# Value products that stream 128 columns instead of 64, and a one-column Exp ahead of each attention

**Trace summary.** How to read it: one execution, slowest core, us unless ns; L and a number is a source line. 1 busy time by engine, 2 the same in 40 slices (tenths; PEclk the granted TensorE clock), 3 DMA queues, 4 the chain that set the end, 5 groups by cost and what they waited for, 6 DMA issues and landing times.

```text
span 2133.4 us, 26695 instructions
## 1 busy us (share of the span) xinstructions
PE 1928.6 (90%) x9633; PEld 1470.7 (69%) x9634; DVE 1234.5 (58%) x1475; ACT 1082.9 (51%) x1482; POOL 162.5 (8%) x262
## 2 busy tenths in 40 slices
PE   4778899989999989999979999999899998989891
PEld 3456677768888868766767666657777676767671
DVE  3754645553433252333444655658878787878784
ACT  3755633433333233433324545558677777767771
POOL 3010000021000050141001000000000000000001
PEclk9979985589999989855858999999999999999996
DMA  8947640049444444210127777779999999999982
GB/s 274 333 160 223 216 136 10 1 124 332 128 126 122 121 125 137 82 30 31 41 79 219 237 234 238 228 241 352 336 320 334 322 330 326 339 324 322 324 309 102
DMA packets 204805, 440.90 MB, mean 207 GB/s; under 512 B 16648, under 2 KB 36160, under 8 KB 204672
## 3 DMA queue, kind: packets, MB, share of 16 engines
q1 hardware_dynamic: 188928, 394.31, 55.5%
q0 software_dynamic: 15744, 44.73, 6.6%
HBM read 413.69 MB, written 25.30 MB: 206 GB/s over the span
## 4 chain that ended last, share of the span: by engine, by line
PE 79%; DVE 9%; ACT 6%; issue 3%; DMA 2%; POOL 0%; SPq 0%; ACTq 0%; DVEq 0%; POOLq 0%
PE ps L511 21%; PE ps L512 19%; PE ps L513 19%; PE ps L949 4%; PE ps L981 3%; PE ps L1199 2%; PE ps L959 2%; DVE wlo L484 2%; ACT whi L480 2%; DMA rawb<-in_mod_w 2%; ACT whi L456 2%; DVE wlo L461 2%; PE ps L1217 1%; PE ps L1162 1%; DVE h L1728 1%
## 5 line engine op out<-in xcount | busy, mean ns | idle before, releaser
L461 DVE TENSOR_TENSOR wlo<-rawb,whi 128x1024 fp32r<-128x1024 f32 x224 | 270.9, 1229 | 346.9 <-ACT whi L456 345.7
L484 DVE TENSOR_TENSOR wlo<-rawb,whi 128x1024 fp32r<-128x1024 f32 x288 | 347.9, 1223 | 166.2 <-ACT whi L480 164.4
L456 ACT ACTIVATE whi<-rawb 128x1024 fp32r<-128x1024 f32 x224 | 232.0, 1055 | 353.8 <-PE ps L513 320.0
L480 ACT ACTIVATE whi<-rawb 128x1024 fp32r<-128x1024 f32 x288 | 303.9, 1061 | 154.0 <-PE ps L513 78.2
L511 PE MATMUL ps<-whi,eT_hi 128*128 128x512 f32 (+1 forms) x768 | 312.7, 407 | 36.2 <-issue 27.0
L484 DVE TENSOR_TENSOR wlo<-rawx,whi 128x1024 fp32r<-128x1024 f32 x240 | 289.5, 1223 | 90.0 <-ACT whi L480 88.7
L480 ACT ACTIVATE whi<-rawx 128x1024 fp32r<-128x1024 f32 x240 | 252.6, 1061 | 109.7 <-PE ps L513 52.7
L512 PE MATMUL ps<-wlo,eT_hi 128*128 128x512 f32 (+1 forms) x768 | 295.1, 384 | 0.0
L513 PE MATMUL ps<-whi,eT_lo 128*128 128x512 f32 (+1 forms) x768 | 293.3, 382 | 0.0
L511 PE MATMUL ps<-whi,hT_hi 128*128 128x512 f32 (+1 forms) x672 | 261.2, 389 | 20.0 <-DVE wlo L461 17.0
L512 PE MATMUL ps<-wlo,hT_hi 128*128 128x512 f32 (+1 forms) x672 | 257.1, 383 | 0.0
(11 more groups left out here) (296 smaller groups left out, 2404.4 us busy)
## 6 DMA issues: line engine op xcount, KB each, us to landing
rawb<-in_od_moe_w_gu SPq DMA_DIRECT2D x192, 512.0 KB, 5.6
rawx<-in_od_moe_w_gu SPq DMA_DIRECT2D x160, 512.0 KB, 5.7
rawb<-in_mod_w SPq DMA_DIRECT2D x96, 512.0 KB, 5.3
rawb<-in_od_moe_w_down SPq DMA_DIRECT2D x96, 512.0 KB, 5.1
rawx<-in_od_moe_w_down SPq DMA_DIRECT2D x80, 512.0 KB, 4.8
rawb<-in_ev_ffn_w_gu SPq DMA_DIRECT2D x44, 512.0 KB, 3.7
rawb<-in_od_w_qkv SPq DMA_DIRECT2D x24, 512.0 KB, 3.7
rawb<-in_ev_w_in SPq DMA_DIRECT2D x22, 512.0 KB, 3.7
```

What stands on the lines that cost most here:

```text
L456: nc.scalar.activation(whi[:, r, :], rawb[:, s, :], ACT.Copy).then_inc(hi_done, 1)
L461: nc.vector.tensor_tensor(wlo[:, r, :], rawb[:, s, :], whi[:, r, :].bitcast(F32), ALU.subtract).then_inc(lo_done, 1)
L480: nc.scalar.activation(whi[:, moe_slot(i), :], moe_raw(j), ACT.Copy).then_inc(hi_done, 1)
L484: nc.vector.tensor_tensor(wlo[:, moe_slot(i), :], moe_raw(i % EB), whi[:, moe_slot(i), :].bitcast(F32), ALU.subtract).then_inc(lo_done, 1)
```

**Starting point.**

| what | value |
|---|---|
| median of three runs | 2131.32 us |
| the profiled execution: its own time / its span | 2135.14 us / 2133.4 us |
| TensorE matmul busy | 1928.6 us (90%) |
| VectorE / ScalarE busy | 1234.5 us (58%) / 1082.9 us (51%) |
| mean granted TensorE clock | 0.883 |
| chain that ended last: PE, DVE, ACT | 79%, 9%, 6% |

**Reference program.**

```python
# attention of a latent tile: context keys and local keys in one softmax
p = _softmax_sink(jnp.concatenate([s_ctx, s_loc], axis=-1), sink_b).astype(v.dtype)
o = (jnp.einsum('bngrqk,bkgd->bnqgrd', p[..., :Lc], cv)
     + jnp.einsum('bngrqk,bnkgd->bnqgrd', p[..., Lc:], vb))
...
# retention, one chunk of 128 rows
att = jnp.einsum('bhqd,bhkd->bhqk', qc, kc) * dmask
o = jnp.einsum('bhqk,bhkv->bhqv', att, vc) + jnp.einsum('bhqd,bhdv->bhqv', qc * q_dec, S)
S = S * chunk_dec + jnp.einsum('bhkd,bhkv->bhdv', kc * k_dec, vc)
```

**Change tried.** The value product of a head takes the columns of both heads of a pair (in the first attention, of both key/value heads) as its moving operand and writes 128 columns of PSUM; the final division picks the 64 columns of each head that belong to it. In the retention a product takes the values (or the state) of its head and the next one and writes 128 columns; the 64 columns of the next head are written again when that head's turn comes. Two one-column Exps are added on ScalarE, after the retention's last Silu and after the norm ahead of the second attention's dense projection.

```diff
--- before.py
+++ after.py
@@ -963,22 +963,20 @@
                 def values(n):
                     i, t, u = unit(n)
                     g, m = u0 + n, m0 + 3 * i + t
-                    head = 2 * i + u
                     pe.wait_ge(at_ptev, g + 1)
                     if m == 0:
                         pe.wait_ge(gn_c, T)
                     if u == 0 and m >= 2:
                         pe.wait_ge(at_done, m - 1)
                     if lay == 0:
-                        o = DH * (head // 4)
-                        vs = [proj[:, 0, O_VA + o:O_VA + o + DH]] if t == 0 else \
-                             [cv0[:, o:o + DH]] + [proj[:, c, O_VA + o:O_VA + o + DH] for c in (1, 2)]
+                        vs = [proj[:, 0, O_VA:O_VA + A_KV]] if t == 0 else \
+                             [cv0[:, :]] + [proj[:, c, O_VA:O_VA + A_KV] for c in (1, 2)]
                     else:
-                        o = DH * head
-                        vs = [proj[:, 0, 2 * C_W + o:2 * C_W + o + DH]] if t == 0 else \
-                             [cv1[:, o:o + DH]] + [proj[:, c, 2 * C_W + o:2 * C_W + o + DH] for c in (1, 2)]
+                        o = P * i
+                        vs = [proj[:, 0, 2 * C_W + o:2 * C_W + o + P]] if t == 0 else \
+                             [cv1[:, o:o + P]] + [proj[:, c, 2 * C_W + o:2 * C_W + o + P] for c in (1, 2)]
                     for c, v in enumerate(vs):
-                        mm = nc.tensor.matmul(ps[:, 6 + m % 2, DH * u:DH * (u + 1)], s_pT[:, g % 2, c * P:(c + 1) * P],
+                        mm = nc.tensor.matmul(ps[:, 6 + m % 2, P * u:P * (u + 1)], s_pT[:, g % 2, c * P:(c + 1) * P],
                                               v, start=(c == 0), stop=(c == len(vs) - 1))
                     if u == 1:
                         mm.then_inc(at_o, 1)
@@ -1005,9 +1003,10 @@
                 for z, t in enumerate((0, 1, 0, 2)):
                     for head in range(8):
                         i, u = head // 2, head % 2
-                        mm = nc.tensor.matmul(ps[DH * u:DH * (u + 1), 4 + z, i * DH:(i + 1) * DH],
+                        w = 2 if i < 3 else 1
+                        mm = nc.tensor.matmul(ps[DH * u:DH * (u + 1), 4 + z, i * DH:(i + w) * DH],
                                               kd[:, z, head * DH:(head + 1) * DH],
-                                              proj0[:, t, O_VR + head * DH:O_VR + (head + 1) * DH], start=True, stop=True)
+                                              proj0[:, t, O_VR + head * DH:O_VR + (head + w) * DH], start=True, stop=True)
                     mm.then_inc(u_ps, 1)
 
                 def turn(i):
@@ -1041,17 +1040,18 @@
                         pe.wait_ge(ss_v, 2)
                     if u == 0:
                         pe.wait_ge(r_qd, i + 1)
+                    w, ws = 2 if j < 7 else 1, 2 if i < 3 else 1
                     for t in range(T):
-                        o = ps[:, 5 + t, DH * j:DH * (j + 1)]
+                        o, os_ = ps[:, 5 + t, DH * j:DH * (j + w)], ps[:, 5 + t, DH * j:DH * (j + ws)]
                         mm = nc.tensor.matmul(o, rat[:, j % 2, t * P:(t + 1) * P],
-                                              proj0[:, t, O_VR + DH * j:O_VR + DH * (j + 1)], start=True, stop=(t == 0))
+                                              proj0[:, t, O_VR + DH * j:O_VR + DH * (j + w)], start=True, stop=(t == 0))
                         if t:
                             sf, sb_ = (S0, SS) if t == 1 else (SS, S0)
                             c = (t - 1) * P
                             if t == 1 and j:
                                 pe.wait_ge(r_o, j)
-                            nc.tensor.matmul(o, rqd[r, i % 2, 0, c:c + P], sf[r, 0, i, :], start=False, stop=False)
-                            mm = nc.tensor.matmul(o, rqd[r, i % 2, 1, c:c + P], sb_[r, 1, i, :], start=False, stop=True)
+                            nc.tensor.matmul(os_, rqd[r, i % 2, 0, c:c + P], sf[r, 0, i:i + ws, :], start=False, stop=False)
+                            mm = nc.tensor.matmul(os_, rqd[r, i % 2, 1, c:c + P], sb_[r, 1, i:i + ws, :], start=False, stop=True)
                     mm.then_inc(r_o, 1)
 
                 turn(0)
@@ -1494,6 +1494,7 @@
                     nc.scalar.activation(rkT[:, i % 2, :], ps[:, 1, 0:T * P], ACT.Copy, scale=SCALE).then_inc(r_q, 1)
                 for t in range(T):
                     nc.scalar.activation(proj0[:, t, O_GR:], proj0[:, t, O_GR:], ACT.Silu).then_inc(gn_a, 1)
+                nc.scalar.activation(first[:, 10:11], first[:, 5:6], ACT.Exp)
 
             def feed(nt, b0, conv):
 
@@ -1654,6 +1655,7 @@
             split_rows(2)
             ahead.to(B_QKV + HL)
             norm(2, 3)
+            nc.scalar.activation(first[:, 11:12], first[:, 5:6], ACT.Exp)
             dense(QKV_CH, GM_DONE[1], proj1, lambda c: prep(1, 0) if c == len(QKV_CH) - 2 else None)
             attention(1)
             turn_in(4)
@@ -1867,6 +1869,11 @@
                         nc.vector.tensor_tensor(a_es[:, m % 3, :], a_neg[:, m % 3, :], sinks[:, 0, 2 * i:2 * i + 2],
                                                 ALU.add).then_inc(at_zs, 1)
 
+                def own_half(lay, i, both):
+
+                    quarters = both.rearrange("p (q d) -> p q d", d=DH)
+                    return quarters[:, i // 2::2, :] if lay == 0 else quarters[:, 0::3, :]
+
                 def finish(k):
 
                     i, t, m = k // 3, k % 3, m0 + k
@@ -1878,7 +1885,7 @@
                     dve.wait_ge(at_o, m + 1)
                     chain(nc.vector.reciprocal(a_rec[:, m % 3, :], tot))
                     nc.vector.tensor_tensor(proj[:, t, P * i:P * (i + 1)].rearrange("p (u d) -> p u d", u=2),
-                                            ps[:, 6 + m % 2, 0:P].rearrange("p (u d) -> p u d", u=2),
+                                            own_half(lay, i, ps[:, 6 + m % 2, 0:2 * P]),
                                             a_rec[:, m % 3, :].unsqueeze(2).to_broadcast([P, 2, DH]), ALU.mult)\
                         .then_inc(at_done, 1)
 
```

**Estimate beforehand.** TensorE at half clock was taken as the bound; with full clock 251 + 28 us becomes about 140, so 2131 - 111 = 2020 us, raised to 2050 us for half-clock stretches left; range 2018 to 2160.

**Outcome.** Faster: a run takes 3.8% less time than it did.

With the change the kernel takes 2050.16 us, the median of four executions (2042.49 to 2057.95), against 2130.6 us before: a ratio of 0.9621, with a 95% interval of 0.9571 to 0.9672. The four times lie in two pairs, 2042.5 and 2043.3 against 2057.0 and 2058.0 us; the profiled execution is the longest of them. Their mean granted clocks go with the pairs, 0.935 and 0.934 against 0.927 and 0.926, so from here on single executions are given where that matters.

What follows compares the result with a forecast made beforehand.

Steps and rivals of the forecast that it cites:

- TensorE bounds these stages at half clock, though it shows busy throughout: Retention and both attentions: TensorE sets the time, at granted clock 0.50 in the second attention; stages last about 38, 71, 142 us.
- The denser stream or the shorter pause keeps the clock full: Retention and both attentions: wider products or earlier table loads keep full clock; 251 + 28 us becomes about 140.
- A widened pass costs 0.06 us more at half clock, 28 us in all: 336 attention passes and 138 retention passes stream 128 columns, each about 0.06 us longer at half clock: 28 us.
- the bad case: Clock stays at 0.50 in all three stages, added columns paid in full: 2131 + 28 - 3 = 2156 us; slower given 0.38.
- All three stages at full clock would give 2020 us: Retention and both attentions keep full clock throughout: 2131 - 111 = 2020 us.
- stretches at half clock will be left: Most of the gain to 2020 us arrives, but some half-clock time remains in the stages: about 2050 us.
- the term of the added columns: Extra cost of streaming 128 columns in 336 attention and 138 retention passes at half clock: 28 us.
- Those stretches lie above all in the retention: The half-clock time left after the change was expected mostly in the retention; no separate size given.
- VectorE and ScalarE stay under TensorE at full clock: In the three stages VectorE and ScalarE do not become the bound, at about 7.5 us busy in 20.

**Why the prediction was right.**

The main cause of the 80 us is TensorE's granted clock in the second attention: 0.50 for 140 us before, 1.00 from 18 us after its start with the change. With the value products of that stage alone at 128 columns (and the PSUM places that this needs), the kernel fell from 2132.99 to 2075.22 us. With only this stage put back to 64 columns in the changed kernel, three of four executions took 2101.6 to 2115.0 us, and the traced one of them (2108.1 us) ran the stage at 0.50 for 140 us; the fourth took 2053.1 us. In the profiled executions the stage takes 147.2 us before and 90.0 after. The first attention shows the same: in four traces with 128 columns it regained the full clock 18 to 38 us after its start, though two of them lost it again, and in four traces with 64 columns it stayed at 0.50 for its 75 us. Why wider products bring the clock back was not shown; that they do was.

Point by point:

- *TensorE bounds these stages at half clock, though it shows busy throughout.* Right. The same number of matmuls took 13.0 us less in the retention, 5.5 in the first attention and 57.2 in the second, 75.7 of the 77.3 us between the traced spans.
- *The denser stream or the shorter pause keeps the clock full.* Half right, and the prediction did not part the two. The columns do it: without the early Exps the kernel took 2050.18 us, as with them (2050.16). In the retention they keep the clock: it was 1.00 within 304 to 308 us instead of 0.84, and with the retention put back to 64 columns it fell to 0.50 there and the stage took 42.7 us. But they do not keep it in the second attention; it falls to 0.50 in the changed kernel too, and the wide stream brings it back. The early Exps alone gave 2068.2 and 2068.7 us in two executions and 2134.3 and 2135.3 in two others. With the table load gone, the same two waits of 0.38 us at the stage's start left the clock at 1.00 in the trace of the Exps alone and were followed by its fall in that of the changed kernel; what decides between the two stays open.
- *A widened pass costs 0.06 us more at half clock, 28 us in all.* This term was mis-sized by a factor of three. In the attention six wide passes take 1.28 us against 1.17 for six narrow ones, 0.018 each, or by this estimate 9 us for all 474 passes. The 0.06 was taken from the retention's score products, whose 128 columns meet 64 rows, and not from a value product; it set the distance of their starts, about 1.53 us for six, against a time from the chain of waits, which has 1.39 for the same six. At full clock six wide value passes take about 0.67 against 0.62 us. So the bad case, with the clock at 0.50 everywhere, would have been about 2131 + 9 - 3 = 2137 and not 2156 us.
- *All three stages at full clock would give 2020 us; stretches at half clock will be left, so about 2050 us.* The amount was right, but that 2050 met the median of 2050.16 is luck: the 30 us between 2020 and 2050 were set without a sum, the term of the added columns was three times too large, and single executions lie between 2042.5 and 2058.0 us.
- *Those stretches lie above all in the retention.* Wrong. The retention held 0.99 over its whole length (30.6 us instead of 43.6). The stretches left are at the start of the second attention, from 868 to 880 us at 0.50, and in the first attention. That one starts at 0.50, because the clock falls already at the end of the retention (0.91 within 326 to 328 us, with TensorE busy for 2.00 of 2 us), and in the traced execution it regained the clock near 365 us and lost it again near 378 us, after 2 us in which VectorE was full with the group norm beside the softmax and TensorE had work for 1.17. That this pause is the cause is not shown: in the trace with the retention put back to 64 columns TensorE had work for only 0.86 of 2 us within 382 to 384 us, with VectorE busy for 1.86, and the clock stayed at 1.00. Where the first attention kept the regained clock, in that trace and in the one of the kernel without the Exps, it took 55.9 us instead of 69.6; those 13.7 us are about the distance between the kernel's two pairs of times (2042.5 and 2043.3, 2057.0 and 2058.0 us), whose mean granted clocks differ too (0.935 and 0.934 against 0.927 and 0.926). That this is what parts them was not traced.
- *VectorE and ScalarE stay under TensorE at full clock.* Right in the second attention, where over 80 us TensorE was busy for 77.2 and the other two for 50.9 and 50.2. In the first, VectorE was the busier one for stretches, as near 378 us.

The Trainium skill, on the page "TensorE: Matmul & The Clock Gate", section "What's actually happening", says that the low clock is the default and that activity releases it. The drop at the second attention's start agrees: before, it followed two microseconds in which TensorE was busy for 0.74 us. The fall in the retention does not show this: there TensorE was busy for 4.00 of 4 us. And the advice that the Trainium skill gives on the same page, section "Why this matters for your kernels", to keep TensorE busy without a break, is not enough in this kernel: with the stage's narrow products it showed busy for 140 of 140 us and stayed at 0.50.

**What to carry to other kernels.**

A TensorE that is busy all the time can still be at half clock: read the granted clock stage by stage before counting its work. Where the clock has been lost at a stage's start and a stream of narrow products does not bring it back, wider products for the first part of the stage can, even if half of what they compute is thrown away: in the second attention two of eight pairs gave as much as all eight (2073.5 and 2075.2 us, against 2133.0 with none). Take pauses out of a stage's start too, but do not rely on it where the outcome changes from one execution to the next, as it did here (2068 or 2134 us with the table load taken out).

**What was not expected of the hardware.**

In the second attention the clock depended on what came before. The same stream with 64-column value products ran at 1.00 for 76 us where the full clock had been kept through the stage's start, and at 0.50 for 140 us where it had been lost, and did not change level by itself in either. This does not hold for every narrow stream: the retention's, at 64 columns, began at full clock and fell to 0.84 within 304 to 308 us and then to 0.50, while TensorE was busy for 4.00 of 4 us.

Doubling the columns of a float32 value pass in the second attention from 64 to 128 cost 9% at half clock (1.28 against 1.17 us for six) and about as much at full clock (0.67 or 0.68 against 0.62). The narrow passes were therefore not bound by their columns alone; that the loading of their weights binds them is likely, but was only argued.
